# Weighted sums of gathered rows ahead of the second token tile's query heads

### What does this kernel compute?

```python
def peer_ffn(hn, wq, subkeys, down, up):
    B, T, D = hn.shape
    N = B * T
    H, K = PEER_HEADS, PEER_TOPK                       # 8, 16
    xt = hn.reshape(N, D)
    q = (xt @ wq).reshape(N, H, 2, PEER_DKEY // 2)
    s = jnp.einsum('nhpd,hpkd->nhpk', q, subkeys).astype(jnp.float32)
    s_half, i_half = lax.top_k(s, K)
    cand_s = (s_half[:, :, 0, :, None] + s_half[:, :, 1, None, :]).reshape(N, H, K * K)
    cand_i = (i_half[:, :, 0, :, None] * PEER_NKEYS + i_half[:, :, 1, None, :]).reshape(N, H, K * K)
    top_s, pos = lax.top_k(cand_s, K)
    eidx = jnp.take_along_axis(cand_i, pos, axis=-1)
    gate = jax.nn.softmax(top_s, axis=-1)
...
        u = down[ec]
        act = jax.nn.gelu(jnp.einsum('cd,chkd->chk', xc, u).astype(jnp.float32)) * gc
        return jnp.einsum('chk,chkd->cd', act.astype(up.dtype), up[ec])
```

### Which lines change?

The eight query heads of token tile 1 move from before the first quad to behind the quads 0 to 7, one each, and that tile's scores from behind quads 0 and 1 to behind quads 8 and 9. ScalarE reads the heads and copies the scores in the matching order. The first 36 picks turn in 12 row buffers; the two that hold query weights join the ring at pick 36. TensorE signals every pick that it has used and not every fourth, and GpSimd waits for the one pick that had the buffer last.

```diff
+        EARLY = len(FREE_ROWS + ROWS_OF_XO)
+        FIRST_ROUNDS = 3 * EARLY
+        def row_of(j):
+
+            return j % EARLY if j < FIRST_ROUNDS else (j - FIRST_ROUNDS + EARLY) % NROWS
+
+        ROUND, LAST_USE, last_of, times = [], [], {}, {}
+        for j in range(TT * PH * TOPK):
+            s = row_of(j)
+            times[s] = times.get(s, 0) + 1
+            ROUND.append(times[s])
+            LAST_USE.append(last_of.get(s))
+            last_of[s] = j
...
             turn_rows(1)
-            for head in range(PH):
-                project_head(head, 1)
...
-                                              rhs=picked_rows[j % NROWS][:, D + 512 * c:D + 512 * c + 512],
+                                              rhs=picked_rows[row_of(j)][:, D + 512 * c:D + 512 * c + 512],
...
-                mm.then_inc(S("rows_used"), 1)
+                    mm.then_inc(S("rows_used"), 1)
...
                 weigh(k)
-                if k < 2:
-                    late_scores(k)
+                if k < PH:
+                    project_head(k, 1)
+                elif k < PH + 2:
+                    late_scores(k - PH)
...
             take_rows(1)
-            for head in range(PH):
-                read_pq(head, 1)
...
-                    act.wait_ge(S("rows_used"), min(k - 1, first // QUAD - 1))
+                    act.wait_ge(S("rows_used"), QUAD * (first // QUAD - 1))
...
                 spread_weights(k)
-                if k < 2:
-                    copy_scores(k)
+                if 1 <= k < PH + 1:
+                    read_pq(k - 1, 1)
+                elif PH + 1 <= k < PH + 3:
+                    copy_scores(k - PH - 1)
...
-                dve.wait_ge(S("rows_used"), QUADS // TT * (t + 1))
+                dve.wait_ge(S("rows_used"), PICKS_OF * (t + 1))
...
-                if j == len(FREE_ROWS + ROWS_OF_XO):
-                    pool.wait_ge(S("pq_done"), PH * TT)
-                if j >= NROWS:
-                    pool.wait_ge(S("rows_used"), (j - NROWS) // QUAD + 1)
-                nc.gpsimd.indirect_dma_start(out=picked_rows[j % NROWS], out_offset=None, in_=w["peer_rows"],
+                if j == FIRST_ROUNDS:
+                    pool.wait_ge(S("pq_done"), PH + 4)
+                if LAST_USE[j] is not None:
+                    pool.wait_ge(S("rows_used"), LAST_USE[j] + 1)
+                nc.gpsimd.indirect_dma_start(out=picked_rows[row_of(j)], out_offset=None, in_=w["peer_rows"],
```

More of the change, by code:

```diff
@@ L2644, in dot @@
             def dot(j):
-                dve.wait_ge(S(f"rows_in_{j % NROWS}"), 16 * (j // NROWS + 1))
-                row = picked_rows[j % NROWS][:, 0:D]
+                dve.wait_ge(S(f"rows_in_{row_of(j)}"), 16 * ROUND[j])
+                row = picked_rows[row_of(j)][:, 0:D]
                 nc.vector.scalar_tensor_tensor(out=row, in0=row, scalar=1.0, in1=xg[:, j // PICKS_OF, :], op0=ALU.mult, op1=ALU.mult,
@@ L2686, in _ @@
             for c, summed in enumerate((S("first_half_summed"), S("rows_used"))):
-                dve.wait_ge(summed, (TT, len(SPREADS))[c])
+                dve.wait_ge(summed, (TT, TT * PICKS_OF)[c])
                 cols = slice(512 * c, 512 * c + 512)
@@ L2766, in _ @@
                     pool.wait_ge(S("tile_done"), tile_no["xo", 1, 1] + 1)
-                if j == len(FREE_ROWS + ROWS_OF_XO):
-                    pool.wait_ge(S("pq_done"), PH * TT)
-                if j >= NROWS:
-                    pool.wait_ge(S("rows_used"), (j - NROWS) // QUAD + 1)
-                nc.gpsimd.indirect_dma_start(out=picked_rows[j % NROWS], out_offset=None, in_=w["peer_rows"],
+                if j == FIRST_ROUNDS:
[3 more added lines that the diff above has]
+                nc.gpsimd.indirect_dma_start(out=picked_rows[row_of(j)], out_offset=None, in_=w["peer_rows"],
                                              in_offset=bass.IndirectOffsetOnAxis(ap=pick_rows[:, j:j + 1], axis=0)).then_inc(
-                                                 S(f"rows_in_{j % NROWS}"), 16)
+                                                 S(f"rows_in_{row_of(j)}"), 16)
         @block.sync
```

### What does the profiler show before the change?

The page is one execution under the profiler, slowest core; times in us unless marked ns, Lnnn a source line. Parts: engine busy times, 40 slices in busy tenths (PEclk is TensorE's granted clock), DMA queues, the critical chain, the costliest instruction groups (busy, mean ns, idle before and its releaser), DMA issues.

```text
span 1739.0 us, 17695 instructions
## 1 busy us (share of the span) xinstructions
PE 1412.0 (81%) x6721; PEld 821.1 (47%) x6721; DVE 734.5 (42%) x1639; ACT 460.0 (26%) x1192; POOL 319.5 (18%) x295
## 2 busy tenths in 40 slices
PE   6999997675775767889999998687777788787787
PEld 5988663332332332447985767333333333333333
DVE  4663241000000000123754417377677675848444
ACT  4454021011100101232644321322322323232323
POOL 3000010000000000001000003254444444444442
PEclk9999989888887887999999999898999989988989
DMA  9534349999999999953412306789999999999996
GB/s 341 197 140 155 112 177 422 421 421 422 421 422 422 421 421 421 420 204 128 161 26 98 132 1 260 272 354 422 421 421 422 421 421 421 422 421 421 413 422 272
DMA packets 84276, 552.54 MB, mean 318 GB/s; under 512 B 13085, under 2 KB 15826, under 8 KB 18398
## 3 DMA queue, kind: packets, MB, share of 16 engines
q1 hardware_dynamic: 36432, 263.57, 37.5%
q0 software_dynamic: 36864, 268.45, 37.3%
q10 hardware_dynamic: 10894, 19.37, 3.2%
HBM read 550.29 MB, written 1.06 MB: 317 GB/s over the span
## 4 chain that ended last, share of the span: by engine, by line
PE 42%; DMA 35%; DVE 13%; ACT 4%; issue 2%; POOL 1%; SPq 1%; PEldq 0%; PEld 0%; DVEq 0%; ACTq 0%
DMA arena<-in_w_dram 22%; DMA arena<-in_peer_rows_dram,small 13%; PE bank L866 11%; PE bank L1605 10%; DVE arena L2647 5%; PE bank L1093 4%; PE bank L732 4%; PE bank L1177 2%; PE bank L1011 2%; PE bank L1553 1%; ACT arena L2060 1%; POOL arena L2771 1%; SPq L2808 1%; PE bank L1533 1%; PE bank L544 1%
## 5 line engine op out<-in xcount | busy, mean ns | idle before, releaser
L1605 PE MATMUL bank<-arena 128*128 128x512 f32 x1024 | 506.8, 655 | 134.0 <-ACT arena L2060 134.0
L1605 PEld LDWEIGHTS bank<-arena 128*128 128x128 f32 x1024 | 209.6, 209 | 429.3 <-issue 257.8
L2771 POOL DMA_INDIRECT arena<-in_peer_rows_dram,small x256 | 293.3, 1146 | 607.3 <-PE bank L1605 282.7
L2647 DVE SCALAR_TENSOR_TENSOR arena<-arena 128x1024 f32<-128x1024 f32 x256 | 312.8, 1225 | 210.5 <-DMA arena<-in_peer_rows_dram,small 207.9
L1093 PE MATMUL bank<-arena 128*32 128x512 f32 x1536 | 229.0, 750 | 139.6 <-DMA arena<-in_w_dram 138.0
L1093 PEld LDWEIGHTS bank<-arena 128*32 128x32 f32 x1536 | 63.3, 133 | 276.7 <-issue 274.7
L2261 DVE TENSOR_TENSOR arena<-arena,bank 128x512 f32<-128x512 f32 x8 | 5.5, 688 | 303.9 <-PE bank L1112 303.9
L2052 ACT ACTIVATE small<-small 128x4 f32<-128x4 f32 (+1 forms) x70 | 14.3, 205 | 431.2 <-DVE arena L2647 431.1
L2757 POOL MEMSET arena<- 128x1536 f32 x3 | 4.0, 1376 | 551.9 <-PE bank L732 551.9
L826 DVE TENSOR_TENSOR slot_lo<-arena,w_in_hi 128x2048 fp32r<-128x2048 f32 x28 | 63.9, 2290 | 51.4 <-ACT w_in_hi L798 51.0
L2060 ACT ACTIVATE arena<-ident,small 128x128 f32<-128x128 f32 x256 | 82.5, 390 | 2.6 <-PE bank L1605 0.3
(11 more groups left out here) (422 smaller groups left out, 1658.8 us busy)
## 6 DMA issues: line engine op xcount, KB each, us to landing
arena<-in_w_dram SPq DMA_DIRECT2D x192, 1024.0 KB, 21.2
arena<-in_packed_first_dram SPq DMA_DIRECT2D x28, 1024.0 KB, 7.4
arena<-in_packed_later_dram SPq DMA_DIRECT2D x28, 1024.0 KB, 8.0
arena<-in_mem_w_dram ACTq DMA_DIRECT2D x8, 1024.0 KB, 9.7
arena<-in_peer_rows_dram,small POOLq DMA_INDIRECT x256, 15.9
arena<-in_packed_later_dram SPq DMA_DIRECT2D x2, 816.0 KB, 13.2
arena<-in_packed_later_dram SPq DMA_DIRECT2D x2, 768.0 KB, 10.0
h<-in_x_dram ACTq DMA_DIRECT2D x1, 1024.0 KB, 5.2
```

Source lines behind the costliest of these rows:

```text
L1605: mm = nc.tensor.matmul(bank[4 + 2 * t + c][:, :], lhsT=diag_w[:, j // QUAD % 2, j % QUAD, :], rhs=picked_rows[j % NROWS][:, D + 512 * c:D ...
L2647: nc.vector.scalar_tensor_tensor(out=row, in0=row, scalar=1.0, in1=xg[:, j // PICKS_OF, :], op0=ALU.mult, op1=ALU.mult, accum_out=dots[:, ...
L2771: nc.gpsimd.indirect_dma_start(out=picked_rows[j % NROWS], out_offset=None, in_=w["peer_rows"], in_offset=bass.IndirectOffsetOnAxis(ap=pic ...
```

### How long did it take before?

| | |
|---|---|
| time, median of 3 runs | 1742.04 us |
| the profiled execution | 1740.99 us, its span 1739.0 us |
| TensorE busy | 1412.0 us, 81% of the span |
| VectorE busy | 734.5 us, 42% |
| one dot product, 128x1024 | 1225 ns, x256 |
| GpSimd waits before picks 12, 14, 18, 22 | 16.62, 10.79, 8.74, 12.39 us |
| what released them | a query head (L1553), then three times a quad's sum (L1605) |
| pick 0 issued; dot product 3 ended | 1057.23 us; 1074.75 us |
| three quads in a row from 1124.06 us | 23.07 us |
| TensorE's granted clock at 1070-1090, 1090-1110, 1110-1130, 1130-1150 us | 1.00, 0.87, 0.79, 1.00 |

### What was expected?

Transfers of the picked rows, 256 picks of 1 MB, were taken to bound the kernel. Holes of 10.7, 4.3 and 7.3 us make 22.3, less 3 for pick 32, about 19: 1742 - 19 = 1723 us, range 1717 to 1731.

### What happened to the run time?

Change in run time: -1.3%.

The changed kernel takes 1719.61 us (median, 1718.11 to 1720.62) against 1741.82 us for the kernel before in the same runs: 22.2 us less, a ratio of 0.9868 with a 95% interval of 0.9851 to 0.9885. The profiled execution took 1720.62 us, its span is 1718.5 us. The instruction count is the same, 17695, and so are the 552.54 MB moved.

The account below looks back on a forecast made before the run.

Parts of the forecast that it names:

- That the path is the transfers, and that a hole closed is time saved: From first pick to last landing, picked-row transfers bound the kernel; the gain of 22.3 - 3 us all reaches the end.
- That the first quad would release its first buffer near 1081 us: At the first quad: weights near 1078.5 us, first buffer back near 1081, ten microseconds before the twelve picks under way landed.
- That TensorE keeps up with heads between the quads: During the eight heads: head plus quad 9.5 to 10.6 us against 9.9 for four landings, so the ring stays supplied.
- What made the holes: Before 1150 us: eight heads (14.53 us), then a quad at lower clock (8.83 us) releasing four buffers together, cost 22.3 us.
- The 3 us held back for pick 32: At pick 32, awaiting the third choice on VectorE: issued near 1140 us as pick 31 lands, a 3 us hole unrecovered.
- The way to end slower: Scalar engine's order stalls each quad some 4 us, 8 x 4 = 32 less 22: 1752 us; chance of slower 0.03.

### Why was the prediction right, and which step of it was not?

A pick is one gather of 1 MB of rows into a buffer; a quad is the weighted sum of four picks on TensorE, after which their buffers can be filled again; a hole is a stretch in which the transfers fall below their full rate, because no buffer is free for the next pick.

The main cause: the transfers of the picked rows bound the last 660 us of the kernel, and before the change they ran short for 22.5 us between 1070 and 1150 us; afterwards for 0.2 us. The holes came from the order of work on TensorE and ScalarE. The copies of token tile 1's scores, which stood on ScalarE ahead of the next quad's weights, account for the largest part: with the scores and their copies moved behind the ninth and tenth quad, and nothing else changed, the kernel took 1730.3 us against 1743.2 (ratio 0.9936), and two of the three holes were closed. The eight query heads ahead of the first quad, moved together with a ring of 12 buffers in place of 14, account for nearly all of the rest: with heads and scores moved and buffers still released four at a time it took 1720.8 us (ratio 0.9871), as much as the whole change (0.9868).

- **That the path is the transfers, and that a hole closed is time saved: right.** The forecast took 22.3 us of holes from the rates of three windows and said that all that is closed reaches the end. In all six kernels the span less the start of the first pick and less the time lost is 658.9 to 660.4 us.
- **That the first quad would release its first buffer near 1081 us, ten microseconds before the twelve picks under way had landed: right.** GpSimd issued into it at 1082.08 us, and the last of the first twelve picks landed near 1093 us. The whole stage began 1.5 us later than in the kernel before (first pick issued at 1058.70, not 1057.23 us).
- **That TensorE keeps up with heads between the quads: right, on the safe side.** The forecast had 9.5 to 10.6 us for a head and a quad against 9.9 for four landings. The first quad and its head took 10.6 us, and the next three quads started about 8.7 us apart. The granted clock was 1.00 from 1090 to 1130 us, where it had been 0.87 and 0.79 with TensorE idle between its quads. Quads five and six started 10.8 and 11.0 us after the one before, since they waited 1.96 and 2.10 us for weights whose dot products had only just ended.
- **What made the holes: only half right.** The forecast blamed the eight heads, the quad at the lower clock and the release of four buffers together for all of them. With the release pick by pick alone the kernel took 1737.3 us, a gain of 5.6 us (ratio 0.9968), and once the order is changed it adds nothing that the times can tell from noise. The second and third hole, 11.6 us, came from something that the forecast did not name for the kernel before: ScalarE waited 10.05 us in front of each score copy with the next quad's weights behind it, and TensorE then idled 3.49 and 6.62 us. The sum was right because it was taken from the transfer rates, which do not ask for the cause; that the change also moved the copies was, for the forecast, luck.
- **The 3 us held back for pick 32: the step that was off in size.** The row numbers of pick 32 come out of a choice on VectorE, worked out between its dot products. The forecast had them 34 us after the dot product of pick 16, which it put near 1104 us, and the issue near 1140 us (its own terms give 1138), just as pick 31 landed. It was issued at 1137.02 us, and pick 31 landed at 1143.3; picks 31 and 32 landed 2.49 us apart, and nothing was lost. The choice took 31.6 us from the dot product of pick 16, not 34, since before the change VectorE had waited 2.65 us for late rows in between. The margin was thin: with heads and scores moved but buffers released four at a time, pick 32 went out at 1138.13 us, 4.5 us ahead of pick 31's landing, and that window fell to 396 GB/s, 1.2 us lost. So the risk was real and its time was wrong. Without this term the forecast would have been 1720 us; it was 1723, with 1719.6 measured.
- **The way to end slower, ScalarE held some 4 us behind each quad by the heads and score copies (1752 us): did not happen.** In the first eight quads TensorE waited for weights 4.27, 0.69, 0, 0, 1.96, 2.10, 0.28 and 0 us. The first is the start itself, where the dot products and a table load come first; before the waits of 1.96 and 2.10 us ScalarE had begun within 0.05 us of the end of the last dot product, so it was not held by a head. "Trainium Architecture — The Big Picture" of the Trainium skill (What this means for kernel authors) says that a matmul on TensorE does not block a copy on VectorE unless a semaphore is put between them. The copies of the kernel before show what such a semaphore costs: the wait also held all that stood behind it in ScalarE's own program, 10.05 us each time.

### What carries over to other kernels?

When a stage is bound by transfers, take the gain from the windows in which the transfer rate falls short, since it holds whatever the cause, and look for the cause separately. Follow each hole one engine further than the wait that ends it: GpSimd was released by TensorE, TensorE by ScalarE, and ScalarE stood in front of a copy that nobody needed for another 90 picks. Work that nobody waits for soon belongs behind the work that returns buffers; a finer release of buffers helps only as long as the coarse one comes too late.

### What did the runs show that was not expected?

- The parts do not add up. The release is worth 5.6 us alone, 2.8 us by the medians beside the later scores (1730.3 to 1727.6 us, with intervals that overlap) and nothing measurable beside the whole order (ratios 0.9871 and 0.9868); each later part takes holes that an earlier one would have taken.
- The ring of 12 buffers, two fewer than before for the first 36 picks, cost nothing that shows: no window of 20 us between 1070 and 1690 us fell below 419 GB/s. Whether 14 buffers from the start would change anything was not tried.
- The median time from a pick's issue to its landing rose from 15.9 to 21.0 us. That goes with the release pick by pick and not with the speed of the kernel: the three kernels that release pick by pick have 20.9 to 21.0 us, the slow one with the release alone (1737.3 us) among them, and the three that release by quads 15.9 to 16.1 us, the one at 1720.8 us among them. Picks issued earlier into a full queue only wait longer there.
